# Layer 1 borders: front tiles in more slots, the first final norm's last group behind GLA's begin, half of the first output chunk inside the last attention head

**Profiler page.** How to read it: one execution, slowest core, us unless ns; L and a number is a source line. 1 busy time by engine, 2 the same in 40 slices (tenths; PEclk the granted TensorE clock), 3 DMA queues, 4 the chain that set the end, 5 groups by cost and what they waited for, 6 DMA issues and landing times.

```text
span 2354.3 us, 47192 instructions; the slowest of 8 cores (2343.8 to 2354.3 us)
## 1 busy us (share of the span) xinstructions
PE 2192.6 (93%) x15355; PEld 1267.9 (54%) x15612; DVE 1530.6 (65%) x1643; ACT 1167.5 (50%) x2155; POOL 1018.9 (43%) x761
## 2 busy tenths in 40 slices
PE   3699999999999999999899999986999899999897
PEld 1246644444764445665566665433666566666543
DVE  1886514577642456555689989587555599899745
ACT  2644312233431234776666666334677666667421
POOL 2510133110023213544688888322354488788700
PEclk8799999999999999999999999998999999999999
DMA  9556445857543572331577867974142278677953
GB/s 180 124 111 139 78 67 116 261 120 120 137 90 61 146 259 68 66 66 37 103 124 122 134 123 124 234 208 141 42 82 51 55 131 134 120 124 119 169 176 143
DMA packets 355259, 288.77 MB, mean 123 GB/s; under 512 B 290128, under 2 KB 306752, under 8 KB 355024
## 3 DMA queue, kind: packets, MB, share of 16 engines
q1 hardware_dynamic: 333408, 207.34, 36.0%
q0 software_dynamic: 21616, 78.39, 21.3%
HBM read 242.31 MB, written 50.33 MB: 124 GB/s over the span
## 4 chain that ended last, share of the span: by engine, by line
PE 79%; DVE 6%; issue 6%; DMA 5%; ACT 2%; POOL 1%; DVEq 0%; SPq 0%; ACTq 0%; POOLq 0%
PE bank L948 27%; PE bank L1371 11%; PE bank L1140 7%; PE bank L1125 6%; PE bank L1357 5%; PE bank L1420 5%; PE bank L1045 5%; PE bank L1403 4%; PE bank L1196 3%; DMA arena<-xs_scratch 2%; DMA wr<-pool_waT 1%; DVE sg L2084 1%; DVE yT L2168 1%; DMA yT<-x 1%; DVE arena L1985 1%
## 5 line engine op out<-in xcount | busy, mean ns | idle before, releaser
L2159 DVE TENSOR_TENSOR_SCAN arena<-arena,bank 128x2048 f32<-128x2048 f32 (+15 forms) x256 | 603.2, 2405 | 79.3 <-ACT arena L1759 79.3
L948 PE MATMUL bank<-hT,wr 128*128 128x512 bf16 x2481 | 568.8, 380 | 15.2 <-DVE sg L2084 6.3
L812 POOL TENSOR_TENSOR arena<-arena 128x2176 bf16<-128x2176 f32 x128 | 488.2, 3814 | 144.6 <-DVE arena L2159 140.9
L1759 ACT ACTIVATE arena<-bank 128x512 f32<-128x512 f32 (+3 forms) x640 | 337.7, 538 | 208.5 <-PE bank L1403 134.3
L948 PEld LDWEIGHTS bank<-hT,wr 128*128 128x128 bf16 x2560 | 247.3, 98 | 303.9 <-issue 20.4
L1371 PE MATMUL bank<-hT,wr 128*128 128x512 bf16 x1478 | 382.3, 380 | 6.3 <-ACT tt L1789 2.4
L1140 PE MATMUL bank<-yT,ow 128*128 128x512 bf16 x1004 | 232.1, 381 | 1.1
L1371 PEld LDWEIGHTS bank<-hT,wr 128*128 128x128 bf16 x1536 | 144.3, 98 | 155.7 <-issue 6.3
L1403 PE MATMUL bank<-arena 128*128 128x512 bf16 (+3 forms) x590 | 201.4, 347 | 12.3 <-ACT arena L1759 11.8
L1125 PE MATMUL bank<-arena,wr 128*128 128x512 bf16 x880 | 205.3, 379 | 1.6 <-DVE arena L1970 0.7
L1970 DVE SCALAR_TENSOR_TENSOR arena<-bank,abT,arena 128x512 f32<-128x512 f32 x120 | 89.0, 750 | 135.5 <-PE bank L1140 131.4
(11 more groups left out here) (182 smaller groups left out, 3147.9 us busy)
## 6 DMA issues: line engine op xcount, KB each, us to landing
arena<-xs_scratch SPq DMA_DIRECT2D x57, 512.0 KB, 6.7
wr<-odd_in_w POOLq DMA_DIRECT2D x56, 512.0 KB, 8.2
arena<-x SPq DMA_DIRECT2D x48, 512.0 KB, 9.0
wr<-even_in_w POOLq DMA_DIRECT2D x32, 512.0 KB, 10.1
y_scratch<-yT SPq DMA_DIRECT2D x64, 256.0 KB, 4.1
xs_scratch<-arena SPq DMA_DIRECT2D x32, 512.0 KB, 3.8
arena<-y_scratch SPq DMA_DIRECT2D x28, 512.0 KB, 8.0
out<-arena SPq DMA_DIRECT2D x28, 512.0 KB, 2.9
```

The source lines that it names most:

```text
L812: e.tensor_tensor(self.w[m % 3], self.P[m % NP][:, 1:PW + 1], self.P[m % NP][:, 0:PW], op=ALU.subtract).then_inc(s.q_w, 1)
L948: mm = e.matmul(pb[:, :], w[:, kc, :], self.hT[:, kc, tg * 512:(tg + 1) * 512], start=(kc == 0), stop=(kc == 7))
L1759: e.activation(self.P[m % NP][:, base + k0:base + k0 + w], banks[G % 3][:, 0:w], AF.Sigmoid, scale=-QS).then_inc(s.a_g, 1)
L2159: e.tensor_tensor_scan(row, row, bass.AP(one.tensor, one.offset, [[512, 128], [0, hi - lo]]), 1.0, op0=ALU.mult, op1=ALU.mult).then_inc(s. ...
```

**Starting point.**

- median of three runs: 2355.11 us
- profiled execution: 2355.82 us, its slowest core spans 2354.3 us
- all cores: 2343.8 to 2354.3 us, granted clock 0.979 to 0.985
- TensorE busy: 2192.6 us (93%)
- VectorE busy: 1530.6 us (65%)
- ScalarE busy: 1167.5 us (50%)
- GpSimd busy: 1018.9 us (43%)
- chain that ended last: TensorE 79%, VectorE 6%, issue 6%, DMA 5%

**Reference program.**

```python
h = rmsnorm(x, norm_g) * (1 + scale) + shift             # D = 1024, 2048 tokens a sequence
# layer 0
y0 = concat(pool_mixer(a), spatial_gating(u, v)) * silu(gate)
x1 = x + gate_res * (y0 @ even_out_w)
# layer 1, from h of x1 (h @ odd_in_w gives all heads and the gate)
yc = rmsnorm(gla(q, k, v, log_a), gla_norm_g)            # 4 heads, chunks of 64
yd = stick_breaking(sq, sk, sv)                          # 8 heads of 128
x2 = x1 + gate_res * (concat(yc, yd) * silu(gate)) @ odd_out_w
out = rmsnorm(x2, final_g)
```

**Change tried.** Front tiles 6 and 7 of sequence 1 go into two slots of the weight ring, and tiles from 8 on into the slots of tile i - 8; tiles 8 to 15 are loaded, squared and written to hT up to two projection tiles earlier. The two weight blocks of GLA for those ring slots are loaded once twelve front tiles are scaled, instead of four. The last final norm of sequence 0 is issued after GLA's four gate-projection matmul groups of sequence 1, its inverse root after their copies, and its eight VectorE multiplies in the two prologue steps of GLA. In the last head, the first bank of output tile 0 takes its GLA half at pair 2 and seven of eight attention blocks at pair 3; the second bank and the last block stay at pair 4. The y and weight loads for it are issued earlier, and the order of the banks is turned.

```diff
--- before.py
+++ after.py
@@ -31,7 +31,7 @@
 NP = 3
 
-OUT_BANKS = ((4, 5, 6, 7), (0, 1, 2, 3, 6))
+OUT_BANKS = ((4, 5, 6, 7), (3, 0, 1, 2, 6))
 
@@ -45,12 +45,12 @@
 
 FRONT_SQ = ({0: (0, 1), 1: (2, 3), 3: (4,), 4: (5,), 5: (6, 7), 7: (8,), 8: (9,), 9: (10, 11), 11: (12,), 12: (13,), 13: (14, 15)},
-            {4: (0, 1), 5: (2, 3), 6: (4,), 7: (5,), 8: (6, 7), 9: (8,), 10: (9,), 11: (10, 11), 12: (12, 13), 13: (14, 15)})
-FRONT_RSTD = ({2: 0, 6: 1, 10: 2, 14: 3}, {6: 0, 9: 1, 12: 2, 14: 3})
+            {4: (0, 1), 5: (2, 3), 6: (4, 5), 7: (6, 7), 8: (8,), 9: (9, 10), 10: (11,), 11: (12,), 12: (13,), 13: (14, 15)})
+FRONT_RSTD = ({2: 0, 6: 1, 10: 2, 14: 3}, {6: 0, 8: 1, 11: 2, 14: 3})
 FRONT_EVAC = ({4 * g + 2 + u: (4 * g + 2 * u, 4 * g + 2 * u + 1) for g in range(4) for u in range(2)},
-              {6: (0, 1), 7: (2, 3), 9: (4, 5), 10: (6, 7), 12: (8, 9), 13: (10, 11), 14: (12, 13), 15: (14, 15)})
+              {6: (0, 1), 7: (2, 3), 8: (4, 5), 9: (6, 7), 11: (8, 9), 12: (10, 11), 14: (12, 13), 15: (14, 15)})
 FRONT_LOAD = ({2: (5, 6), 3: (7, 8), 6: (9, 10), 7: (11, 12), 10: (13, 14), 11: (15,)},
-              {6: (6, 7), 7: (8, 9), 9: (10, 11), 10: (12, 13), 12: (14, 15)})
+              {6: (8, 9), 7: (10, 11), 8: (12, 13), 11: (14, 15)})
 X_RELOAD = {6: (8, 9), 7: (10, 11), 10: (12, 13), 11: (14, 15)}
@@ -212,9 +212,9 @@
         nt = [v.rearrange("p a b -> p (a b)") for v in self.wT]
         self.nacc = [self.P[(64 * b + 63) % NP][:, D:2 * D] for b in range(NSEQ)]
-        odd_xf = [self.P[63 % NP][:, 0:D], self.xt[2], nt[63 % 3][:, 0:2 * D].bitcast(F32)]
-        odd_xf += [self.sv[1].rearrange("p a b -> p (a b)").bitcast(F32)]
+        odd_xf = [self.P[63 % NP][:, 0:D], self.xt[2]]
         odd_xf += [v.bitcast(F32) for v in (self.sqT[1], self.skT[1])]
+        odd_xf += [nt[63 % 3][:, 0:2 * D].bitcast(F32), self.sv[1].rearrange("p a b -> p (a b)").bitcast(F32)]
         even_front = even_xf[0:4] + [self.tt2[:, :]]
@@ -402,6 +402,11 @@
 
     def front_tile(self, F, i):
+        if F == 3 and i in (6, 7):
+            slot = self.W[self.at[("qk" if i == 6 else "gv"), 1, 0]][1]
+            return self.wring[slot][:, :, :].rearrange("p a b -> p (a b)").bitcast(F32)
+        if F == 3 and i > 7:
+            return self.xf[F][(i - 8) % len(self.xf[F])]
         return self.xf[F][i % len(self.xf[F])]
@@ -466,8 +471,13 @@
         l, b = divmod(F, 2)
         src = self.d["x"][b] if l == 0 else self.xs[b]
-        nb = len(self.xf[F])
-        if i >= nb:
+        nb = 8 if F == 3 else len(self.xf[F])
+        if F == 3 and i in (6, 7):
+            e.wait_ge(s.p_sG, 32)
+        elif i >= 14 and F == 3:
+            e.wait_ge(s.d_ev, NT * F + i - 5)
+            e.wait_ge(s.a_hT, NT * F + i - 5)
+        elif i >= nb:
             e.wait_ge(s.d_ev, NT * F + i - nb + 1)
@@ -543,11 +553,19 @@
             e.wait_ge(s.wt[n % 3], 16 * (n // 3 + 1))
         self.sp_yload(e, O, 1)
+        self.sp_load(e, O, 4)
+        if b == 0:
+            for i in range(1, 4):
+                self.sp_front(e, 3, i)
+        self.sp_load(e, O, 5)
         self.sp_load(e, O, 6)
         if b == 0:
-            for i in range(1, 6):
+            for i in range(4, 6):
                 self.sp_front(e, 3, i)
         self.sp_load(e, O, 7)
+        if b == 0:
+            for i in range(6, 8):
+                self.sp_front(e, 3, i)
         for m in range(NT + 3):
@@ -630,7 +648,9 @@
             if b == 0:
                 for i in range(NT):
-                    if i == 4:
+                    if i == 12:
+                        e.wait_ge(s.d_ev, 48 + 8)
+                        e.wait_ge(s.a_hT, 48 + 8)
                         for n in ("qk", "gv"):
@@ -783,11 +803,11 @@
                 e.wait_ge(s.p_sO, m - 2)
             e.dma_start_transpose(out=self.wT[m % 3], in_=self.w[m % 3]).then_inc(s.wt[m % 3], 16)
-            if m - 64 * b == 59:
+            if m - 64 * b == 57:
                 e.wait_ge(s.p_n, 24)
                 e.wait_ge(s.p_sO, 64 * b + 56)
                 self.sp_yload(e, 2 + b, 0)
-            for i in {60: (0, 1), 61: (2,), 63: (3, 4, 5)}.get(m - 64 * b, ()):
+            for i in {60: (0, 1), 61: (2,), 63: (3,)}.get(m - 64 * b, ()):
                 self.sp_load(e, 2 + b, i)
@@ -818,8 +838,8 @@
             for p in range(8):
                 n = 64 * b + 8 * hh + p
-                if (hh, p) in ((6, 3), (6, 6), (7, 0), (7, 1)):
-                    self.wload(e, ("oa", 1, b, ((6, 3), (6, 6), (7, 0), (7, 1)).index((hh, p))))
+                if (hh, p) in ((6, 1), (6, 4), (6, 7), (7, 0)):
+                    self.wload(e, ("oa", 1, b, ((6, 1), (6, 4), (6, 7), (7, 0)).index((hh, p))))
                 if n + LEAD - 1 < 64 * (b + 1):
@@ -1094,14 +1114,14 @@
         if l == 0:
             e.wait_ge(s.d_u, 32 * b + (31 if n < 2 else 32))
-        elif n < 3:
+        elif n == 0:
+            e.wait_ge(s.a_pc, 96 * (b + 1))
+        elif n < 4:
             e.wait_ge(s.a_g, NCP * 64 * (b + 1))
-        elif n == 3:
-            e.wait_ge(s.a_pc, 96 * (b + 1))
         else:
             e.wait_ge(s.a_G, 32 * (b + 1))
 
-    def pe_out_tile(self, e, l, b, m):
+    def pe_out_tile(self, e, l, b, m, step=None):
 
@@ -1109,44 +1129,58 @@
         obanks = OUT_BANKS[l]
         nb = len(obanks)
-        if m == 0:
+        def part(ci, half, j0, j1):
+            n, c = 2 * m + ci, 2 * cp + ci
+            pb = self.banks[obanks[n % nb]]
+            for j in range(j0, j1):
+                if half == 0:
+                    w, y = self.oa_block(l, b, j)[:, c * 128:(c + 1) * 128], self.yset[l][oi % 2][j // 4][:, j % 4, :]
+                else:
+                    w, y = self.ow[:, j, c * 128:(c + 1) * 128], self.yT[:, j, tg * 512:(tg + 1) * 512]
+                mm = e.matmul(pb[:, :], w, y, start=(half == 0 and j == 0), stop=(half == 1 and j == 7))
+            return mm
+        if m == 0 and step in (None, 0):
             for k in range(4):
                 _, slot, need, _ = self.W[self.at["oa", l, b, k]]
                 e.wait_ge(s.wr[slot], need)
-        if m % 4 == 0:
+        if m % 4 == 0 and step in (None, 0):
             e.wait_ge(s.yl[oi % 2], 32 * (2 * O + oi // 2 + 1))
         for ci in range(2):
-            n, c = 2 * m + ci, 2 * cp + ci
+            n = 2 * m + ci
+            if n == 0 and step in (1, 2):
+                continue
             if n >= nb:
                 e.wait_ge(s.d_om, 32 * O + n - nb + 1)
-            else:
+            elif step in (None, 2) or (step == 0 and n == 0):
                 self.pe_out_first(e, l, b, n)
-            for j in range(8):
-                e.matmul(self.banks[obanks[n % nb]][:, :], self.oa_block(l, b, j)[:, c * 128:(c + 1) * 128],
-                         self.yset[l][oi % 2][j // 4][:, j % 4, :], start=(j == 0), stop=False)
+            if step is None or (step == 0 and ci == 0) or (step == 2 and ci == 1):
+                part(ci, 0, 0, 8)
+        if step == 0:
+            return
+        if step == 1:
+            e.wait_ge(s.ow, 32 * (O + 1))
+            e.wait_ge(s.d_ysb, 32 * b + 25)
+            part(0, 1, 0, 7)
+            return
         if O < 3:
             for i in FRONT_SQ[l].get(m - 1, ()):
                 if i % 4 == 3:
                     self.pe_norm_group(e, O + 1, i // 4)
-        if m == 0:
+        if m == 0 and l == 0:
             e.wait_ge(s.ow, 32 * (O + 1))
         if l == 1:
             e.wait_ge(s.d_ysb, 32 * (b + 1) - {3: 3, 0: 2, 2: 1, 1: 0}[tg])
         else:
             e.wait_ge(s.q_y, 32 * b + 26 + 2 * tg)
         for ci in range(2):
-            n, c = 2 * m + ci, 2 * cp + ci
-            for j in range(8):
-                mm = e.matmul(self.banks[obanks[n % nb]][:, :], self.ow[:, j, c * 128:(c + 1) * 128],
-                              self.yT[:, j, tg * 512:(tg + 1) * 512], start=False, stop=(j == 7))
-            mm.then_inc(s.p_o, 1)
+            part(ci, 1, 7 if step == 2 and ci == 0 else 0, 8).then_inc(s.p_o, 1)
         if l == 1 and m in (4, 8, 12):
             self.pe_last_norm(e, b, m - 1)
 
     def pe_out(self, e, l, b):
         for m in range(EARLY if l else 0, NT):
             self.pe_out_tile(e, l, b, m)
-        if l == 1:
+        if l == 1 and b == 1:
             self.pe_last_norm(e, b, NT - 1)
@@ -1161,12 +1195,14 @@
                 e.wait_ge(s.a_rstd, 4 * (3 + b))
             elif b == 1 and tg >= 2:
-                e.wait_ge(s.d_om, 64 + 26 + tg)
+                e.wait_ge(s.d_om, 64 + {2: 30, 3: 26}[tg])
             for kc in range(8):
                 mm = e.matmul(banks[GLR_BANKS[b][tg]][:, :], self.wglr[:, kc, :], self.hT[:, kc, tg * 512:(tg + 1) * 512],
                               start=(kc == 0), stop=(kc == 7))
             mm.then_inc(s.p_glr, 1)
 
+        if b == 1:
+            self.pe_last_norm(e, 0, NT - 1)
         e.wait_ge(s.d_om, 32 * (2 + b))
@@ -1457,8 +1493,10 @@
```

(29 more changed lines are left out.)

**Forecast.** TensorE waiting for VectorE was taken to bound the border between the first sequence's projection and the second's GLA. Savings of 7 + 13 - 2 + 2 = 20 us gave 2335 us, range 2326 to 2349.

**Outcome.** The kernel now needs 0.83% less time.

The changed kernel takes 2335.6 us, the median of four runs (2335.19 to 2335.82), against 2355.11 us for the kernel before: ratio 0.9917, 95% interval 0.9898 to 0.9937, so 19.5 us faster.

What follows compares the result with a forecast made beforehand.

Steps and rivals of the forecast that it cites:

- moved the last norm behind GLA's begin for 11 us, and 2 more of clock: Border to second GLA: GLA's first matmuls start as the projection ends, saving 11 us, plus 2 from TensorE's higher clock.
- TensorE's whole wait of 11.02 us: End of first sequence's projection: TensorE stood 11.02 us before the last final norm, waiting for VectorE.
- The front in more slots and earlier: 7 us: First projection: squares and sums come one or two tiles sooner, early waits mostly go; 7 us saved with the clock.
- Some 4 us of waits left in the projection: First projection: VectorE limits the front's gain, pressed into the same twelve tiles, so some 4 us of waits stay.
- the wait of 7.64 us: First projection: TensorE waits 7.64 us for VectorE before the front norm of group 2; should mostly go.
- the wait of 2.40 us: First projection: TensorE waits 2.40 us for VectorE before the front norm of group 3; should mostly go.
- Two us given back in GLA: GLA prologue: the eight multiplies now in VectorE's queue there return some 2 us as a wait for k, q or scan.
- Two us from the early half chunk: Last head: the half chunk fills waits of 0.88 and 2.62 us, about 2 us in all over both sequences.
- The way to the other side: GLA's prologue: final multiplies, stores and late weight loads hold it some 25 us, ending at 2360 us; slower 0.04.

**Why the prediction was right in its total and wrong in its shares.**

The forecast was 2335 us (2326 to 2349); 2335.6 us was measured, against 2355.1 us before. The main cause of the gain is that VectorE's queue is shorter around the border between the first sequence's output projection and the second one's GLA. TensorE waits there for VectorE in both kernels. The border and the projection ahead of it took 126.2 us before and 109.5 us after (medians over the cores), of which 3.0 us came back in GLA. No matmul was removed.

- *The prediction moved the last norm behind GLA's begin for 11 us, and 2 more of clock.* This is the term that was mis-sized. With that part alone put back, the border grew by 7.9 us (13.7 to 21.6), GLA took 2.8 us less, and the kernel took 2342.6 us, 7.0 us more. The prediction took TensorE's whole wait of 11.02 us ahead of the norm for the norm's price and let GLA's first matmuls start as the projection ends. In the changed kernel three of the four gate-projection groups do start then, but the fourth waits 3.35 us more for hT. The profile names a square of ScalarE as what ended the 11.02 us; the square in turn waited for VectorE, which took up the last projection tile at 1626.75 us, 8 us after TensorE's last projection matmul had ended at 1618.71 us. Most of the wait was that backlog, and GLA's gate projection waits for it as well, since the same queue writes hT. What the deferral takes out of VectorE's queue is the idle time for the inverse root and eight multiplies, 2.5 + 5.3 us = 7.8 us, and that is the size measured. The clock does not show as a term of its own: the first values took 3.48 us before (core 4) and 1.91 us in the changed kernel (core 1), and yet the stretch that they begin got 1.1 us longer.
- *The front in more slots and earlier: 7 us, all of it in the projection.* Right in kind, too small in all. With the front put back the projection took 101.3 instead of 95.8 us, and the border 17.5 instead of 13.7 us: 9.3 us, and 10.7 us in the kernel's time. The step that was missing is the second of these: with the earlier front VectorE finishes hT 8.1 us after the projection's last matmul instead of 11.9 us. That is where most of the missing part of the norm's 11 us belonged. By the records of one core of each kernel, 2.5 of the 3.8 us are writes of hT that moved ahead of the last front sum, and 1.3 us are VectorE operations that GpSimd slows less.
- *Some 4 us of waits left in the projection, because VectorE is full.* Between 5.8 and 9.0 us were left, by core, instead of 10.9 to 13.8 us. On the four cores with the shorter waits the granted clock was 0.964 over this stretch, on the others 1.00, and all eight took 95.1 to 96.0 us for it: TensorE's clock was not what bounded it. VectorE's load does, as read from a stretch before the wait of 7.64 us that was busy for 15.08 of 15.40 us, but not at the last front norm: there VectorE itself stood idle for 4.14 us in the changed kernel (3.60 and 1.03 us before) for a square of ScalarE, which waited 4.31 us for a load of x. The prediction had put the wait of 2.40 us down to VectorE too.
- *Two us given back in GLA.* 3.0 us: 1.1 to the first state matmul and 1.9 in the rest of GLA (2.2 us in all in a second profiled execution), and they go when the multiplies are put back ahead (10.7 and 190.1 us again).
- *Two us from the early half chunk, filling waits of 0.88 and 2.62 us.* The sum is about right (0.5 and 0.6 us in the two heads; with the matmuls put back 0.8 and 0.5 us, and 2.3 us in the time, within the intervals of both). The wait of 0.88 us stood in 15 of the 16 last heads (two sequences on eight cores) of the kernel before and in none of the changed one's. The wait of 2.62 us is not filled: it stands ahead of the chunk in program order and is still 2.62 us after.
- *The way to the other side: the final multiplies, their stores and the late weight loads hold GLA's prologue for some 25 us.* They do not: GLA's own loss is those 3.0 us.

Slots and tables of the front need each other. New slots with the old order took 2346.3 us, the new order with the old slots 2342.3 us, both together 2335.8 us; putting both back took 2346.3 us. So the slots alone gave nothing, the order alone about 4 us, and both about 10.5 us. Whether the old order with loads that are never late would do as well was not settled: ScalarE still waited 10.0 us for a load in that run.

The over-credited norm and the under-credited front lay on the same stretch and their errors nearly cancelled; that the total came within 1 us is luck in this part and no proof of the shares. Some 1 to 2 us of the 19.5 us are a smaller distance between the slowest and the median core, which stays unexplained.

**What to carry to other kernels.**

A long wait of TensorE at the seam of two stages need not be the price of the instruction behind it. Ask when the in-order engine that feeds both stages takes up its last item of the old one: what is moved out of that queue saves its own length there (7.8 us here, less the 2.8 us that came back in GLA), and the backlog itself has to be worked off by starting the feeding work earlier in the old stage (3.8 us here). Work that is ready belongs ahead of an operation that waits for a load: two tiles' writes of hT, 2.5 us, moved into such a wait. Buffers and order go together: more slots without an earlier order gave nothing here, with loads that still came 10.0 us late, and an earlier order without slots moved the wait to the loads (12.1 us).

**What the runs showed of the hardware.**

Some of VectorE's operations get longer while GpSimd works. VectorE's timeline before (core 4), then GpSimd's:

```profile
1611.25 5.77 DVE L1985 SCALAR_TENSOR_TENSOR arena<-arena,vcols,junk 128x512 f32<-128x512 f32 x4
1616.94 2.28 DVE L2017 TENSOR_TENSOR arena<-arena 128x1024 f32<-128x1024 bf16 x1
1619.15 1.40 DVE L1970 SCALAR_TENSOR_TENSOR arena<-bank,abT,arena 128x512 f32<-128x512 f32 x2
...
1622.97 2.74 DVE L1985 SCALAR_TENSOR_TENSOR arena<-arena,vcols,junk 128x512 f32<-128x512 f32 x4
```
```profile
1611.38 6.76 POOL L644 TENSOR_TENSOR arena<-arena,rsf 128x512 f32<-128x512 f32 x4 [13.42 <-ACT rsf L1535]
```

The four multiplies at 1611.25 took 5.77 us beside GpSimd's four and 2.74 us alone; with the sum behind them (2.28 instead of 1.21 us) that is 4.1 us of delay in VectorE's queue ahead of the last projection tile. In the changed kernel GpSimd's same four operations (1603.42 to 1610.1 us, core 1) met VectorE's scalings:

```profile
1603.42 1.22 DVE L2061 TENSOR_TENSOR arena<-arena 128x1024 f32<-128x1024 bf16 x1
1604.55 1.40 DVE L2011 SCALAR_TENSOR_TENSOR arena<-bank,abT,arena 128x512 f32<-128x512 f32 x2
1605.87 1.67 DVE L1894 TENSOR_TENSOR arena<-arena,rsf 128x512 f32<-128x512 f32 x1
1607.65 1.30 DVE L1904 TENSOR_SCALAR hT<-arena,A,abT 128x512 bf16<-128x512 f32 x1
1608.88 1.75 DVE L1894 TENSOR_TENSOR arena<-arena,rsf 128x512 f32<-128x512 f32 x1
```

L1894 took 1.67 and 1.75 us instead of 0.68, L1904 1.30 instead of 0.55: 2.8 us. L2011, which reads one of its two tensors from a bank, kept its 1.40 us. The Trainium skill, on the page "SBUF — State Buffer" in the section "Who interferes with whom", says that VectorE and GpSimd share a pair of ports that one of them holds for a whole instruction, and that VectorE needs it when both inputs are in SBUF or in its two-port modes. The rows agree, the undisturbed L2011 with them. L2061, with both inputs in SBUF, kept its 1.22 us; it began at the same 1603.42 us as GpSimd's first operation. The overlap cost VectorE 4.1 us before and 2.8 us after, and this 1.3 us is part of the 3.8 us that the front gives at the border; no run isolated it.
